# Block sums and residual scaling on VectorE, one block difference on GpSimd, and two interleaved down quarters in a feed-forward stage

### What does this kernel compute?

```python
def rms_norm(x, g=None):
    y = x * lax.rsqrt(jnp.mean(x * x, axis=-1, keepdims=True) + EPS)
    return y if g is None else y * g

def finish_layer(h, o_ret, rg, o_mla, gr, gm, lp):
    ...
    h = h + (mixed @ lp['w_out']).astype(h.dtype)
    u = jax.nn.relu(rms_norm(h, lp['norm_ffn']) @ lp['w_up'])
    return h + ((u * u) @ lp['w_down']).astype(h.dtype)
```

### Which lines change?

The residual's scaling (8 tiles) moves from GpSimd to VectorE, after the up tiles 2 to 5 of the first chunk; the mean square is made after the first up tile instead of the fourth, and the reciprocal later, in the second chunk. Of the four weight sums of each quarter three move to VectorE, and one, the difference of two raw blocks for P7, stays on GpSimd. The first two products of quarters 0 and 1 are interleaved in every chunk: P1, P1, P2, P2, then the rest of quarter 0, then the rest of quarter 1. An add now waits for the last add into the same block of the residual.

```diff
+ORDER = [(0, P1), (1, P1), (0, P2), (1, P2)] + [(d, x) for d in range(2) for x in (P6, P5, P7, P3, P4)] + [(d, x) for d in (2, 3) for x in range(UNITS)]
+AT = {u: UP_TILES + n for n, u in enumerate(ORDER)}
+SUMS = {(1, P1): (0, P5), (0, P2): (0, P6), (0, P5): (0, P3), (0, P3): (1, P5), (0, P4): (1, P6), (1, P5): (1, P3),
+        **{(d, x): (d, y) for d in (2, 3) for x, y in ((P1, P5), (P2, P6), (P5, P3))}}
 def place(e):
-    return (c, None) + divmod(at - UP_TILES, UNITS)
+    return (c, None) + ORDER[at - UP_TILES]
...
+        def block_sum(c, d, x):
+
+            r = 16 * c + UP_TILES + 2 * d
+            a, b = (self.raw[n % 4][:].rearrange("p (k two) n -> p two k n", two=2) for n in (r, r + 1))
+            one, two, op = {P5: (b[:, 0], b[:, 1], ALU.add), P6: (self.sums[P5][:], a[:, 0], ALU.subtract),
+                            P3: (a[:, 1], self.sums[P6][:], ALU.subtract)}[x]
...
+            if c or d:
+                self.split(dve, PER_CHUNK * (c if d else c - 1) + AT[(d - 1) % STEPS_DOWN, x])
+            tt(self.sums[x][:], one, two, op).then_inc(self.summed, 1)
...
+        def scale_residual(*tiles):
+            dve.wait_ge(self.mean_done, 1)
+            for k in tiles:
+                of = halves(m.h[:, k, N_META:T])
+                tt(of, of, self.ms[:], ALU.mult).then_inc(self.h_scaled, 1)
...
             for n in REFILLED[e]:
+                c1, j1, d1, x1 = place(n)
+                if j1 is None and (d1, x1) in SUMS:
+                    block_sum(c1, *SUMS[d1, x1])
                 self.split_lo(dve, n)
+            if e == 1:
+                mean_of_squares()
+            if 2 <= e < 6:
+                scale_residual(2 * e - 4, 2 * e - 3)
+            if e == PER_CHUNK + 1:
+                nc.vector.reciprocal(halves(real(m.rx)), self.ms[:]).then_inc(self.mean_done, 1)
 
     def gpsimd(self, pool):
-        pool.wait_ge(self.mean_done, 1)
-        for k in range(KD):
-            of = halves(m.h[:, k, N_META:T])
-            tt(of, of, self.ms[:], ALU.mult).then_inc(self.summed, 1)
         for n in range(CHUNKS * STEPS_DOWN):
...
-            tt(s1, b[:, 0], b[:, 1], ALU.add).then_inc(self.summed, 1)
...
-            tt(s2, s1, a[:, 0], ALU.subtract).then_inc(self.summed, 1)
...
-            tt(s3, a[:, 0], b[:, 0], ALU.subtract).then_inc(self.summed, 1)
...
-            tt(s4, a[:, 1], s2, ALU.subtract).then_inc(self.summed, 1)
+            self.nc.gpsimd.tensor_tensor(self.sums[P7][:], a[:, 0], b[:, 0], ALU.subtract).then_inc(self.pool_summed, 1)
...
     def tensor(self, pe):
-            if e == 3:
+            if e == 0:
                 pe.wait_ge(m.sq_sum, KD)
```

More of the change, by code:

```diff
@@ L2303 @@
 B11, B21, B22, T1, T2, T3, T4 = range(UNITS)
+ORDER = [(0, P1), (1, P1), (0, P2), (1, P2)] + [(d, x) for d in range(2) for x in (P6, P5, P7, P3, P4)] + [(d, x) for d in (2, 3) for x in range(UNITS)]
+AT = {u: UP_TILES + n for n, u in enumerate(ORDER)}
+SCALED = [(d, x) for d, x in ORDER if x in (P2, P7, P3, P4)]
+SUMS = {(1, P1): (0, P5), (0, P2): (0, P6), (0, P5): (0, P3), (0, P3): (1, P5), (0, P4): (1, P6), (1, P5): (1, P3),
+        **{(d, x): (d, y) for d in (2, 3) for x, y in ((P1, P5), (P2, P6), (P5, P3))}}
 def place(e):
@@ L2359, in __init__ @@
         self.relu = ring.emptied_by[1]
[L2360 to L2363, removed]
+        (self.pool_summed, self.summed, self.u_hi, self.u_step, self.u_lo, self.added,
+         self.ms_done, self.mean_done, self.h_scaled, self.scaled, self.y_out) = (sem("ff_" + x) for x in (
+             "pool_summed", "summed", "u_hi", "u_step", "u_lo", "added",
+             "ms_done", "mean_done", "h_scaled", "scaled", "y_out"))
         self.first = Linear(CHUNKS, lambda i, s: m.d_up[s], (KD, KD), None)
@@ L2373, in added_at @@
     def added_at(self, c, d, x):
-        return UNITS * (STEPS_DOWN * c + d) + x + 1
+        return len(ORDER) * c + AT[d, x] - UP_TILES + 1
     def source(self, e):
@@ L2397, in sums_at, with all_summed @@
     def sums_at(self, c, d, x):
-        return KD + 4 * (STEPS_DOWN * c + d) + {P5: 1, P6: 2, P7: 3, P3: 4}[x]
+        return 3 * (STEPS_DOWN * c + d) + {P5: 1, P6: 2, P3: 3}[x]
+    def all_summed(self, engine, c, d, x):
+        if x == P7:
+            engine.wait_ge(self.pool_summed, STEPS_DOWN * c + d + 1)
+        else:
+            engine.wait_ge(self.summed, self.sums_at(c, d, x))
     def split(self, engine, e):
@@ L2418, in sync @@
                     d = (n0 - UP_TILES) // 2
-                    self.split(sp, PER_CHUNK * c0 + UP_TILES + UNITS * d + (P4 if n0 % 2 else P2))
-                    sp.wait_ge(self.summed, self.sums_at(c0, d, P7 if n0 % 2 else P3))
+                    self.split(sp, PER_CHUNK * c0 + AT[d, P4 if n0 % 2 else P2])
+                    self.all_summed(sp, c0, d, P7)
+                    if n0 % 2:
+                        self.all_summed(sp, c0, d, P5)
+                    else:
+                        self.all_summed(sp, c0, d, P3)
             src = m.d_up[UP_TILES * c + n] if n < UP_TILES else m.d_down[c // 2][c % 2][n - UP_TILES]
@@ L2424, in sync @@
             if d < STEPS_DOWN - 1:
-                sp.wait_ge(self.scaled, 4 * d + 4)
+                sp.wait_ge(self.scaled, SCALED.index((d, P4)) + 1)
                 for t in (2 * d, 2 * d + 1):
@@ L2429, in sync @@
                 for n, (t, b) in enumerate(((2 * d, 0), (2 * d + 1, 1), (2 * d, 1), (2 * d + 1, 0))):
-                    sp.wait_ge(self.scaled, 4 * d + n + 1)
+                    sp.wait_ge(self.scaled, SCALED.index((d, (P2, P7, P3, P4)[n])) + 1)
                     sp.dma_start(m.o_y[:, t, b * HF:(b + 1) * HF], self.acc(t, b)).then_inc(self.y_out, 16)
@@ L2438, in split_hi @@
         elif x in self.sums:
-            act.wait_ge(self.summed, self.sums_at(c, d, x))
+            self.all_summed(act, c, d, x)
         else:
@@ L2503, in take_tile, with add @@
                    ALU.subtract).then_inc(self.u_lo, 1)
[L2505 to L2514, removed]
+        def add(c, d, x):
+            bank, t, b, last = {P1: (X, 0, 0, P2), P2: (Y, 0, 0, P1), P6: (X, 0, 1, P3), P5: (Z, 1, 1, P7), P7: (X, 1, 1, P5), P3: (Z, 0, 1, P6),
+                                P4: (X, 1, 0, P4)}[x]
+            self.made(dve, PER_CHUNK * c + AT[d, x])
+            if last in (P1, P5, P6):
+                dve.wait_ge(self.added, self.added_at(c, d, last))
+            elif c:
+                dve.wait_ge(self.added, self.added_at(c - 1, d, last))
+            else:
+                dve.wait_ge(self.h_scaled, 2 * d + t + 1)
+            of = self.acc(2 * d + t, b)
+            tt(of, self.banks(d)[bank], of, ALU.add).then_inc(self.added, 1)
@@ new lines, in block_sum @@
+        def block_sum(c, d, x):
[3 more added lines that the diff above has]
+                            P3: (a[:, 1], self.sums[P6][:], ALU.subtract)}[x]
+            if x == P5:
+                dve.wait_ge(self.loaded[(r + 1) % 4], self.loads(r + 1))
+                dve.wait_ge(self.loaded[r % 4], self.loads(r))
+            if x in (P6, P3):
+                dve.wait_ge(self.summed, self.sums_at(c, d, P5 if x == P6 else P6))
+            if c or d:
+                self.split(dve, PER_CHUNK * (c if d else c - 1) + AT[(d - 1) % STEPS_DOWN, x])
+            tt(self.sums[x][:], one, two, op).then_inc(self.summed, 1)
@@ L2516, in finish, with mean_of_squares @@
+        def mean_of_squares():
+            dve.wait_ge(self.ms_done, 1)
+            nc.vector.tensor_scalar(self.ms[:], ps[3][:, :, 0:HF], 1.0 / D, EPS, ALU.mult, ALU.add).then_inc(self.mean_done, 1)
+        def scale_residual(*tiles):
[3 more added lines that the diff above has]
+                tt(of, of, self.ms[:], ALU.mult).then_inc(self.h_scaled, 1)
+        X, Y, Z = range(3)
         def finish(d, n, t, b):
@@ L2524, in vector @@
             else:
[L2525 to L2528, removed]
+                add(c, d, x)
                 if c == CHUNKS - 1 and x in (P2, P7, P3, P4):
                     n = (P2, P7, P3, P4).index(x)
-                    if d == 0 and n == 0:
-                        dve.wait_ge(self.inv_done, 1)
-                    finish(d, n, *((a, 0), (b, 1), (a, 1), (b, 0))[n])
@@ L2534, in vector @@
-            if e == 3:
[L2535 to L2539, removed]
+                    if (d, x) == SCALED[0]:
+                        dve.wait_ge(self.mean_done, 2)
+                    finish(d, n, *((2 * d, 0), (2 * d + 1, 1), (2 * d, 1), (2 * d + 1, 0))[n])
@@ L2540, in vector @@
             for n in REFILLED[e]:
+                c1, j1, d1, x1 = place(n)
+                if j1 is None and (d1, x1) in SUMS:
+                    block_sum(c1, *SUMS[d1, x1])
                 self.split_lo(dve, n)
-    def gpsimd(self, pool):
-        nc, m = self.nc, self.m
-        tt = nc.gpsimd.tensor_tensor
-        pool.wait_ge(self.mean_done, 1)
-        for k in range(KD):
-            of = halves(m.h[:, k, N_META:T])
-            tt(of, of, self.ms[:], ALU.mult).then_inc(self.summed, 1)
```

(23 more changed lines are left out.)

### Where does the old version spend its time?

One profiled execution on the slowest core, in us unless ns is written; L12 is line 12 of the kernel. 1 busy time (PEld: TensorE's weight loads), 2 busy tenths in 40 slices (PEclk: granted clock), 3 DMA queues, 4 the chain that ended last, 5 costly groups with the idle time before them and its releaser, 6 DMA issues.

```text
span 1391.8 us, 31255 instructions
## 1 busy us (share of the span) xinstructions
PE 1344.6 (97%) x10947; PEld 1278.7 (92%) x10947; DVE 893.2 (64%) x1733; ACT 662.6 (48%) x1617; POOL 385.3 (28%) x541
## 2 busy tenths in 40 slices
PE   7999999999999999999999999999996998989988
PEld 7887889999999999999898888999996998989987
DVE  5765565455746746647546666555778678677687
ACT  5653442465655655656445555322333344343342
POOL 0610000455545545545200000001444124033131
PEclk9999999999999999999999999999997999999999
DMA  6033221565646656556535554243322322323322
GB/s 241 19 115 108 70 70 55 181 180 162 177 136 188 175 149 183 170 158 179 165 124 185 198 172 164 81 123 115 126 92 63 120 77 83 107 68 93 105 61 77
DMA packets 110645, 177.92 MB, mean 128 GB/s; under 512 B 13217, under 2 KB 84706, under 8 KB 108770
## 3 DMA queue, kind: packets, MB, share of 16 engines
q1 hardware_dynamic: 110498, 176.05, 40.8%
HBM read 163.98 MB, written 11.89 MB: 126 GB/s over the span
## 4 chain that ended last, share of the span: by engine, by line
PE 80%; DVE 6%; issue 3%; ACT 1%; SPq 1%; POOL 0%; DMA 0%; ACTq 0%; POOLq 0%; DVEq 0%
PE ps L1382 25%; PE ps L2591 12%; PE ps L1844 9%; PE ps L2614 9%; PE ps L1669 8%; PE ps L659 5%; PE ps L1408 2%; PE ps L725 1%; DVE ff_w_lo L2449 1%; DVE ring_lo L2449 1%; PE ps L745 1%; PE ps L1895 1%; PE ps L1884 1%; PE ps L1398 1%; DVE u_sq L2492 1%
## 5 line engine op out<-in xcount | busy, mean ns | idle before, releaser
L1382 PE MATMUL ps<-wq_hi,ct_hi 128*128 128x260 f32 x1024 | 301.4, 294 | 1.4 <-POOL ct_lo L1064 1.4
L1382 PE MATMUL ps<-wq_hi,ct_lo 128*128 128x260 f32 x1024 | 289.5, 283 | 0.0
L1382 PE MATMUL ps<-wq_lo,ct_hi 128*128 128x260 f32 x1024 | 289.3, 283 | 0.0
L1064 POOL TENSOR_TENSOR ct_lo<-ct_raw,ct_hi 128x256 fp32r<-128x256 f32 x256 | 189.3, 740 | 359.1 <-ACT ct_hi L1120 195.4
L1229 DVE TENSOR_REDUCE k_sums<-k_squares 128x8 f32<-128x512 f32 (+1 forms) x256 | 175.3, 685 | 172.5 <-ACT k_squares L1127 170.0
L1127 ACT ACTIVATE k_squares<-ps 128x512 f32<-128x512 f32 x256 | 153.3, 599 | 169.1 <-PE ps L1382 165.1
L1382 PEld LDWEIGHTS ps<-wq_hi,ct_hi 128*128 128x128 f32 x1024 | 193.2, 189 | 4.9 <-issue 3.8
L1382 PEld LDWEIGHTS ps<-wq_lo,ct_hi 128*128 128x128 f32 x1024 | 193.2, 189 | 0.0
L1382 PEld LDWEIGHTS ps<-wq_hi,ct_lo 128*128 128x128 f32 x1024 | 192.7, 188 | 0.0
L1844 PE MATMUL ps<-x_hi,ring_hi 128*128 128x260 f32 x384 | 113.1, 295 | 1.4 <-DVE gates L2073 1.4
L1844 PE MATMUL ps<-x_lo,ring_hi 128*128 128x260 f32 x384 | 108.6, 283 | 0.0
(11 more groups left out here) (369 smaller groups left out, 3650.9 us busy)
## 6 DMA issues: line engine op xcount, KB each, us to landing
ct_raw<-in_ct SPq DMA_DIRECT2D x256, 144.0 KB, 2.3
c_values<-in_c SPq DMA_DIRECT2D x256, 128.0 KB, 2.3
ring_raw<-in_wmain SPq DMA_DIRECT2D x40, 512.0 KB, 4.2
ring_raw<-in_up SPq DMA_DIRECT2D x16, 512.0 KB, 3.6
ff_raw<-in_up SPq DMA_DIRECT2D x16, 512.0 KB, 3.6
ring_raw<-in_down SPq DMA_DIRECT2D x16, 512.0 KB, 3.6
ff_raw<-in_down SPq DMA_DIRECT2D x16, 512.0 KB, 3.6
z_scratch<-z_staged SPq DMA_DIRECT2D x16, 268.0 KB, 4.5
```

The lines of the kernel that those rows point to most:

```text
L1064: nc.gpsimd.tensor_tensor(ctl[:, j, :], ct[:, half, j, 0:KVL], cth[:, j, :].bitcast(F32), ALU.subtract).then_inc(ct_lo, 1)
L1382: mm = nc.tensor.matmul(k_ps[j % 2][:, f, 0:WQN], ch[:, j, r * P:(r + 1) * P], of_sequence(w, b)[:, r, f, :], start=(r == 0 and x == 0), s ...
```

### How fast was the old version?

| | us |
|---|---|
| median of 3 runs | 1392.83 |
| the profiled execution, its own time | 1393.77 |
| its span in the trace | 1391.8 |
| TensorE matmul busy | 1344.6 (97%) |
| VectorE busy | 893.2 (64%) |
| ScalarE busy | 662.6 (48%) |
| GpSimd busy | 385.3 (28%) |
| chain that ended last: TensorE | 80% of the span |
| chain that ended last: VectorE | 6% of the span |

### What was predicted before the run?

The feed-forward stage was taken as bound by TensorE as long as its inputs come in time. About 9 us back at the first turn and 3 at each later one, 18 us in all, gave 1375 us, range 1363 to 1388.

### Did it help?

The edit saved 1.3% of the run time.

The changed kernel takes 1375.36 us (median of 4 runs, 1373.57 to 1378.46) beside 1392.81 for the kernel before: a ratio of 0.9874, 95% interval 0.9852 to 0.9896, 17.5 us faster.

The account below looks back on a forecast made before the run.

Parts of the forecast that it names:

- the first turn: First chunk, from up tiles to down products: 14.2 us lost by missing matmuls, about 9 of the 14 expected back.
- the three later ones: Later chunks' turns from up tiles to down products: about 3 of 6 us expected back at each.
- the order's share: At the turns: four products of 1.4 us go ahead of the one needing VectorE's add, where TensorE idles 3.39 us.
- VectorE's account: 48 sums of about 0.68 us and 8 scalings of about 0.7 add 38 us to VectorE, most of it paid back.
- The way to the other side: In all 16 down quarters VectorE needs 10.7 us for TensorE's 9.9 and sets the pace: 13 us, ending near 1405.

### Why was the prediction right, and which step failed?

**The main cause.** The time fell by 17.5 us. In the profiled executions the feed-forward stage became 17.0 us shorter, 12.1 of them at one place, where the first chunk turns from up tiles to down products: VectorE is no longer held up there by GpSimd work running beside it, and so no longer hands its operands to TensorE that late. With the scaling and three of the four sums taken off GpSimd and the old order of products kept, the kernel took 1376.5 us (1394.6 for the kernel before beside it) against 1375.4 for the whole change (1392.8), with the same 370.6 us for the stage. That the hold-up is a matter of GpSimd being at work, shown the other way round: eight GpSimd multiplications whose output nobody reads, added to a kernel with the scaling already on VectorE, cost 10.5 us (1387.4 to 1397.9) and stretched a VectorE sum of 260 elements from 0.42 to 1.27 us.

**The total** was forecast at 1375 us and measured 1375.4. That it fits so closely is luck: the first turn gave 3 us more than forecast and the three later ones 4 less.

**The first turn**, forecast to give back 9 us for the stretched VectorE operations and the order together: it gave 12.1 (57.1 to 45.0 us from the first chunk's first down product to the second chunk's first up product). Mechanism right, size too small. Besides TensorE's waits, 4.5, 3.0 and 3.0 us before against 2.1 and 0.4 after, the 20 us stretch of the turn was granted a mean clock of 0.91 instead of 0.57, so less of it ran at the lower of the clock's two levels after those waits.

**The step that failed is the order's share**: "the first and second product of another quarter ... ahead of the first product that needs that add", which was to fill the 3.39 us of idle time that the forecast read at the second turn, and so to give 3 of 6 us at each later one. The three later down parts gave 0.8, 2.1 and 1.8 us, 4.7 instead of 9, and with the old order put back they are as short (46.2, 46.2, 48.1 against 46.5, 46.5, 48.8). Of the four products that now stand ahead two stood there before, so the order adds 2.8 us of work, and TensorE idles as long at the second turn as before: 0.51 and 3.39 us before, 2.12 and 1.84 after. The add it waits for stands in VectorE's in-order list, which after the change holds the sums too and runs without a pause through the turn; other work for TensorE moves the wait and does not shorten that list. By itself, with sums and scaling still on GpSimd, the new order is worth 8.5 us by the medians of its runs (1386.1 against 1394.6 for the kernel before beside it), so it is not useless; it and the sums' move pay for the same waits. With the scaling moved, the time is 1387.4 us without either, 1377.5 with the order, 1376.5 with the sums, 1375.4 with both (the kernel before beside them: 1393.7, 1394.6, 1394.6, 1392.8).

**VectorE's account** held: 38 us of added work were forecast, 39 measured (6.3 for the scalings, 48 sums of 0.683), "most of it paid back". More than all was: VectorE's busy time fell from 893.2 to 887.5 us.

**The way to the other side**, that GpSimd's one remaining difference stretches a VectorE operation by about a microsecond in a quarter, is there (a split of 1.75 us instead of 0.68 at the second turn), but VectorE did not set the pace of the quarters: between the turns the 20 us stretches hold 167 to 171 matmuls, full rate.

**What stays open.** That the scaling acts through the hold-up was tried by itself. For the sums it rests on the traces: with the scaling on VectorE and the sums on GpSimd, TensorE waits 2.63 us at the first turn for an operation stretched to 1.64 us; with three sums on VectorE as well, the operation takes 0.70 us and that wait is gone. The sums' move without the scaling's in the old order was not run. The profile before has ScalarE waiting for a GpSimd sum for 1.0 us in the whole stage, which speaks against their lateness. Where the later turns' 4.7 us come from is not shown in full: in the last chunk TensorE's waits fell from 7.7 to 5.7 us, but the second and third gave 0.8 and 2.1 us, and down parts of unchanged code differ by 1.3 us (47.3 and 48.6 in the kernel before). The 6.3 us for the scaling's move contain the earlier mean square; the later reciprocal, tried alone, gave nothing (1393.7 us).

### What carries over to other kernels?

Before work is put on an idle GpSimd, look at what VectorE's operations take while GpSimd runs: here the "free" engine cost VectorE about as much as doing the work itself, and handing VectorE 39 us of work left it 5.7 us less busy. Where TensorE waits for one engine's in-order list, reordering TensorE's products and shortening that list can be two prices for one wait; do not add them untried. And undo each part of a change that won: here the most elaborate part, the interleaving, could be left out (1376.5 us against 1375.4).

### What did the runs show of the hardware?

A VectorE operation on two operands in SBUF, beside GpSimd operations that follow each other closely, took about as long as GpSimd's, at 260 elements as at 520: 1.52 us for 260 (0.42 alone) and 1.67 for 520 (0.70 alone), beside GpSimd operations of 1.47 to 1.75 us. VectorE's add from PSUM, with only one operand in SBUF, kept 0.42 us, in the middle of a GpSimd operation. Timeline of the change, GpSimd and VectorE:

```profile
1148.22 1.85 POOL L2597 TENSOR_TENSOR ff_sum<-ring_raw,ring_raw 128x512 f32<-128x512 f32 x1 [5.73 <-DMA ring_raw<-in_down]
...
1148.25 0.68 DVE L2465 TENSOR_TENSOR ring_lo<-ff_sum,ring_hi 128x512 fp32r<-128x512 f32 x1
...
1148.85 0.42 DVE L2533 TENSOR_TENSOR x_again<-ps,x_again 128x260 f32<-128x260 f32 x1
1149.19 1.43 DVE L2465 TENSOR_TENSOR ring_lo<-ff_raw,ring_hi 128x512 fp32r<-128x512 f32 x1
```

The split behind the add, with both operands in SBUF, took 1.43 us instead of 0.68. The price can also fall on GpSimd: the split that started within 0.03 us of its operation kept 0.68 us, and the GpSimd difference took 1.85 us, where a difference of the same size took 1.29 at 1159.01 in the same trace.

The Trainium skill, "SBUF — State Buffer", section "SBUF: two separate sides", calls the port pair that the two engines share an exclusive lock, held for a whole instruction, against which a VectorE operation with two SBUF inputs contends when GpSimd reads SBUF. This case's traces agree: 0.42 to 1.52 us with two SBUF operands, 0.42 unchanged with one in PSUM.
